# Memory's keys and values computed in the opening and kept in DRAM, with one joint norm between the mixer and the cross attention

**Trace summary.** The page is one execution under the profiler, slowest core; times in us unless marked ns, Lnnn a source line. Parts: engine busy times, 40 slices in busy tenths (PEclk is TensorE's granted clock), DMA queues, the critical chain, the costliest instruction groups (busy, mean ns, idle before and its releaser), DMA issues.

```text
span 2089.9 us, 31041 instructions
## 1 busy us (share of the span) xinstructions
PE 2050.8 (98%) x12730; PEld 1794.5 (86%) x12730; DVE 1489.5 (71%) x2127; ACT 852.3 (41%) x1226; POOL 47.3 (2%) x60
## 2 busy tenths in 40 slices
PE   7999999999999999999999999999999999999998
PEld 6889989888888778898999988787688888999897
DVE  7889858687635764585877777776566468769595
ACT  4223424422233672543343444566443434424243
POOL 3000000000000000000000000000030000000000
PEclk9999999999999999999999999999999999999999
DMA  9552222454424112232222232300233122222222
GB/s 375 189 200 101 101 101 102 168 214 181 181 91 141 57 52 95 74 108 101 101 101 101 101 122 101 141 30 33 73 109 121 41 81 111 101 101 100 101 101 111
DMA packets 37711, 241.06 MB, mean 115 GB/s; under 512 B 4774, under 2 KB 7078, under 8 KB 9832
## 3 DMA queue, kind: packets, MB, share of 16 engines
q1 hardware_dynamic: 36092, 234.72, 31.2%
q10 hardware_dynamic: 1516, 4.94, 0.6%
HBM read 230.73 MB, written 6.29 MB: 113 GB/s over the span
## 4 chain that ended last, share of the span: by engine, by line
PE 90%; DVE 6%; ACT 2%; issue 1%; DMA 1%; SPq 0%; POOL 0%; DVEq 0%; ACTq 0%
PE ps L722 88%; PE ps L1228 1%; DVE ada_acc L2588 1%; ACT w_hi L1650 1%; DVE w_lo L2387 1%; DMA ada_slot<-in_ada 0%; DVE w_lo L2970 0%; ACT square L1650 0%; DVE w_lo L2712 0%; ACT normed L1650 0%; DVE act_lo L2453 0%; DVE normed L2933 0%; DVE act L2933 0%; DMA normed<-unrot 0%; ACT act L1650 0%
## 5 line engine op out<-in xcount | busy, mean ns | idle before, releaser
L722 PE MATMUL ps<-act_hi,w_hi 128*128 128x512 f32 (+1 forms) x1616 | 572.8, 354 | 0.0
L722 PE MATMUL ps<-act_hi,w_lo 128*128 128x512 f32 (+1 forms) x1616 | 565.8, 350 | 0.0
L722 PE MATMUL ps<-act_lo,w_hi 128*128 128x512 f32 (+1 forms) x1616 | 558.3, 350 | 1.3 <-ACT act_hi L1650 0.9
L1650 ACT ACTIVATE w_hi<-raw 128x2048 fp32r<-128x2048 f32 (+3 forms) x206 | 339.7, 1654 | 285.2 <-PE ps L722 275.9
L722 PEld LDWEIGHTS ps<-act_hi,w_hi 128*128 128x128 f32 x1616 | 306.0, 189 | 42.0 <-issue 0.9
L722 PEld LDWEIGHTS ps<-act_lo,w_hi 128*128 128x128 f32 x1616 | 305.7, 189 | 40.7 <-DVE act_lo L3579 2.0
L722 PEld LDWEIGHTS ps<-act_hi,w_lo 128*128 128x128 f32 x1616 | 305.9, 189 | 40.1
L722 PE MATMUL ps<-hid_hi,w_hi 128*128 128x512 f32 (+1 forms) x680 | 260.6, 383 | 3.3 <-DVE hid_lo L2960 1.7
L722 PE MATMUL ps<-hid_lo,w_hi 128*128 128x512 f32 (+1 forms) x680 | 259.7, 382 | 0.0
L722 PE MATMUL ps<-hid_hi,w_lo 128*128 128x512 f32 (+1 forms) x680 | 259.5, 382 | 0.0
L2387 DVE TENSOR_TENSOR w_lo<-raw,w_hi 128x2048 fp32r<-128x2048 f32 x78 | 180.6, 2315 | 46.3 <-ACT w_hi L1650 45.8
(11 more groups left out here) (436 smaller groups left out, 3366.6 us busy)
## 6 DMA issues: line engine op xcount, KB each, us to landing
raw<-in_weights SPq DMA_DIRECT2D x176, 1024.0 KB, 4.8
ada_raw<-in_ada SPq DMA_DIRECT2D x14, 1024.0 KB, 4.9
conv_raw<-in_ada SPq DMA_DIRECT2D x12, 1024.0 KB, 4.9
ada_slot<-in_ada SPq DMA_DIRECT2D x6, 1024.0 KB, 14.4
zconv_raw<-in_ada SPq DMA_DIRECT2D x4, 1024.0 KB, 7.3
bias_rows<-biasrow SPq DMA_DIRECT2D x8, 320.0 KB, 17.0
x<-in_x SPq DMA_DIRECT2D x1, 2048.0 KB, 8.0
table<-bias_rows ACTq DMA_DIRECT2D x1, 2048.0 KB, 8.5
```

The lines of the kernel that those rows point to most:

```text
L722: return nc.tensor.matmul(out, lhsT, rhs, start=start, stop=stop)
L1650: return nc.scalar.activation(out, in_, func, **kw)
```

**Old kernel.**

| what | value |
|---|---|
| median of 3 runs | 2090.09 us |
| time of the profiled execution | 2091.94 us |
| its span in the profile | 2089.9 us |
| PE busy | 2050.8 us (98%) |
| DVE busy | 1489.5 us (71%) |
| ACT busy | 852.3 us (41%) |
| POOL busy | 47.3 us (2%) |
| chain that ended last | PE 90%, DVE 6%, ACT 2%, issue 1%, DMA 1% |
| HBM traffic | 113 GB/s over the span |

**Computes.**

```python
def second_block(x, mem, ...):
        h = rms_norm_2(x, mix_norm_pre[l])
        y = hybrid_mixer(h, rel_bias, ...)
        x = x + rms_norm_2(y, mix_norm_post[l])
        h = rms_norm_2(x, xattn_norm_pre[l])
        y = memory_cross_attention(h, rms_norm_2(mem, mem_norm[l]), w_xq[l], w_xkv[l], w_xo[l])
        x = x + rms_norm_2(y, xattn_norm_post[l])
        h = rms_norm_2(x, ffn_norm_pre[l])
        y = swiglu_ffn(h, w_gate_up[l], w_down[l])
        x = x + rms_norm_2(y, ffn_norm_post[l])

def memory_cross_attention(h, mem_n, w_xq, w_xkv, w_xo):
    q = (h @ w_xq).reshape(B, S, XATTN_HEADS, XATTN_HEAD_DIM) * (XATTN_HEAD_DIM ** -0.5)
    k, v = jnp.split(mem_n @ w_xkv, 2, axis=-1)
    ...
    p = jax.nn.softmax(jnp.einsum('bshd,bmhd->bhsm', q, k).astype(jnp.float32), axis=-1)
    o = jnp.einsum('bhsm,bmhd->bshd', p.astype(v.dtype), v).reshape(B, S, D_MODEL)
    return o @ w_xo
```

**Modification.** The eight memory blocks move from behind `out2` to the opening. There the memory is normed, its weights go through the same two slots (`raw`), and the products alternate with the `ada` blocks on VectorE; ScalarE copies them to `kv`, one transfer of 2 MB writes them to DRAM (`kept_kv`), and two transfers bring keys and values back near `out2`. Between `out2` and `xq` the joint norm of the `xo` stage is used, so `joint` becomes a function that is called twice, and `xq` starts as the last feed-forward layer does (`two_blocks`, `block_by_halves`). The eight bias rows are made once with eight partitions (2 matmuls for 32) and are spread to 128 partitions by a transfer from DRAM to DRAM. The diff, cut to its core:

```diff
@@ -641,20 +660,33 @@
                     .then_inc(ada_first_in[b], 16)
 
 
-            for u in range(2):
-                sp.dma_start(rel[64 * u:64 * u + 32, :], ten["rel"]).then_inc(rel_in, 16)
-            sp.dma_start(selector[64:97, :], ten["selector"]).then_inc(sel_in, 16)
+            def load_memory(q):
+                src = ten["weights"][bass.ds((MEMORY_AT + q) * BLOCK, BLOCK)]
+                sp.dma_start(raw[q % 2][:].rearrange("p t n -> p (t n)"),
+                             src.rearrange("(p n) -> p n", p=P)).then_inc(kv_in[q % 2], 16)
+
+            sp.dma_start(mem_raw[:], ten["mem"]).then_inc(mem_in, 16)
+            sp.dma_start(rel[0:32, :], ten["rel"]).then_inc(rel_in, 16)
+            load_memory(0)
+            sp.dma_start(ident, ten["consts"][:, 0:P]).then_inc(ident_in, 16)
             sp.dma_start(x[:], ten["x"]).then_inc(x_in, 16)
+            load_memory(1)
             load_first(0)
-            load_first(1)
-            sp.dma_start(ident, ten["consts"][:, 0:P]).then_inc(ident_in, 16)
-            for b in range(2, ADA_FIRST):
-                load_first(b)
+            sp.wait_ge(brow_copied, 1)
+            sp.dma_start(one_row, biasrow[:]).then_inc(brow_out, 16)
+            for q in range(2, MEMORY_BLOCKS):
+                sp.wait_ge(kv_low, 2 * q - 2)
+                load_memory(q)
+                load_first(q - 1)
+            load_first(ADA_FIRST - 1)
+            sp.wait_ge(kv_low, 2 * MEMORY_BLOCKS - 2)
             load(0, 0)
+            sp.wait_ge(kv_low, 2 * MEMORY_BLOCKS)
             load(0, 1)
-            sp.wait_ge(brow_copied, 8)
-            for h in range(8):
-                sp.dma_start(scratch[h], biasrow[h][:]).then_inc(brow_out, 16)
+            sp.wait_ge(kv_out, MEMORY_BLOCKS)
+            sp.dma_start(kept_kv, kv[:]).then_inc(kv_kept, 16)
+            sp.wait_ge(brow_out, 16)
+            sp.dma_start(scratch, one_row.unsqueeze(1).to_broadcast([8, P, NDIST])).then_inc(brow_spread, 16)
             next_load(1, 0)
             next_ada(ADA_FIRST, 0)
             next_ada(ADA_FIRST + 1, 1)
@@ -698,14 +730,17 @@
             for i, at in enumerate(STORED):
                 b = AT["kvc"] + i
                 next_load(b // 2, b % 2, AT["kvc"] + at)
-            with sp.Fori(AT["out2"] // 2, NB // 2 - 1) as p:
+            with sp.Fori(AT["out2"] // 2, AT["xq"] // 2) as p:
                 for k in range(2):
                     next_load(p, k)
+            with sp.Fori(AT["xq"] // 2, NX // 2 - 1) as p:
+                for k in range(2):
+                    next_load(p, k, 2 * p + k + MEMORY_BLOCKS)
             sp.wait_ge(x_kept, 16)
             sp.wait_ge(block_done, done(SEVEN[-1]))
             sp.dma_start(x[:, 0:6, :].rearrange("p t n -> p (t n)"), kept).then_inc(x_back, 16)
             for k in range(2):
-                next_load(NB // 2 - 1, k)
+                next_load(NX // 2 - 1, k, NB - 2 + k)
...
@@ -1335,33 +1373,66 @@
                 pe.wait_ge(filled, 1)
                 mm(ps[:, 6, k:k + 1], ones[:], ones[:, 0:1]).then_inc(block_done, 1)
 
-            pe.wait_ge(sel_in, 32)
+            pe.wait_ge(sel_in, 16)
             pe.wait_ge(relb_ready, 1)
-            for pair in range(4):
-                if pair >= 2:
-                    pe.wait_ge(brow_copied, 2 * pair - 2)
-                k = 4 * (pair % 2)
-                for first, end in ((0, S), (S, NDIST)):
+            for first, end in ((0, S), (S, NDIST)):
+                last = mm(ps[0:8, first // S, 0:end - first], rel[:], selector[:, first:end])
+            last.then_inc(brow_sum, 1)
+
+            pe.wait_ge(mem_added, 1)
+            for i in range(2):
+                last = mm(ps[:, 6, i:i + 1], mem_total[:, i * P:i * P + P], ones[:, 0:1])
+            last.then_inc(mem_summed, 1)
+            pe.wait_ge(ident_in, 16)
+            pe.wait_ge(mem_inverted, 1)
+            for i in range(2):
+                last = mm(ps[:, 6, MEM + i * P:MEM + i * P + P],
+                          rinv[:, NT + i:NT + i + 1].to_broadcast([P, P]), ident)
+            last.then_inc(mem_spread, 1)
+
+            def memory_block(q):
+
+                k = q % 2
+                if q == 0:
+                    pe.wait_ge(brow_copied, 1)
+                if q >= 2:
+                    pe.wait_ge(kv_out, q - 1)
+                for t in range(DT):
+                    if t in (0, 4):
+                        if q == 0:
+                            pe.wait_ge(mem_low, t // 4 + 1)
+                        pe.wait_ge(kv_low, 2 * q + t // 4 + 1)
                     for u in range(2):
-                        rows = slice(64 * u, 64 * u + 33)
-                        last = mm(ps[:, k + 2 * u + first // S, 0:end - first],
-                                  relb[rows, 2 * pair + u, :], selector[rows, first:end])
-                last.then_inc(brow_sum, 1)
-            pe.wait_ge(brow_copied, 8)
+                        out, cut = ps[:, 2 * k + u, 0:256], slice(u * P, u * P + P)
+                        if q < 4:
+                            mm(out, w_hi[k][:, t, cut], keys_hi[:, t, :], t == 0, False)
+                            mm(out, w_hi[k][:, t, cut], keys_lo[:, t, :], False, False)
+                            last = mm(out, kv_w_lo[:, t, cut], keys_hi[:, t, :], False, t == DT - 1)
+                        else:
+                            mm(out, keys_hi[:, t, cut], w_hi[k][:, t, :], t == 0, False)
+                            mm(out, keys_lo[:, t, cut], w_hi[k][:, t, :], False, False)
+                            last = mm(out, keys_hi[:, t, cut], kv_w_lo[:, t, :], False, t == DT - 1)
+                    if t in (3, 7):
+                        last.then_inc(kv_half, 1)
+
+            for q in range(3):
+                memory_block(q)
             begin_stats()
             pe.wait_ge(sq_ready, DT)
             add_columns(square[0])
             add_columns(square[1], stop=True).then_inc(ms_ready, 1)
-            ada_columns(0)
-            pe.wait_ge(ident_in, 16)
+            memory_block(3)
+            memory_block(4)
             pe.wait_ge(rinv_ready, 1)
             for i in range(NT):
                 last = mm(ps[:, 5, i * P:i * P + P], rinv[:, i:i + 1].to_broadcast([P, P]), ident)
             last.then_inc(rstd_ready, 1)
             norms[0] += 1
-            keep_warm(4 * WARM)
+            memory_block(5)
+            ada_columns(0)
+            memory_block(6)
             ada_columns(1)
-            keep_warm(5 * WARM)
+            memory_block(7)
             ffn(0, AT["ffn1"], 0)
 
 
@@ -1590,30 +1661,12 @@
             piece(b, 4, DT)
             piece(b + 1, 4, DT)
             wait(md, "m3")
-            stats(MEM // P)
             block_fm(b // 2 + 1, 0, [(mixed_hi, mixed_lo)] * 2, offset=4)
-            last_block(b + 3, mixed_hi, mixed_lo)
-            memory = [(mn_hi, mn_lo)] * 2
-
-            def sums_alone():
-                begin_stats()
-                end_sums()
-
-            for q in range(8):
-                b = AT["memk"] + q
-                if q < 4:
-                    block_fm(b // 2, b % 2, memory, (mem_ready, 0), n=MEM, offset=4,
-                             between=spread if q == 1 else None)
-                else:
-                    block_tm(b // 2, b % 2, mn_hi, mn_lo, tokens=2, offset=4,
-                             between=sums_alone if q == 4 else None)
-                if q == 0:
-                    end_sums()
-                if q == 4:
-                    spread()
-            with pe.Fori(0, 2) as i:
-                for k in range(2):
-                    block_fm(AT["xq"] // 2 + i, k, act, (act_ready, 44), offset=4)
+            last_block(b + 3, mixed_hi, mixed_lo, begin=begin_three_stats)
+            three_stats()
+            two_blocks(AT["xq"], 44, 4, rounded=32)
+            block_by_halves(AT["xq"] + 2, 4)
+            block_fm(AT["xq"] // 2 + 1, 1, act, offset=4)
             pe.wait_ge(block_used, used(AT["xq"] + 2))
 
...
+            def memory_high(q):
+                act.wait_ge(kv_in[q % 2], 16 * (q // 2 + 1))
+                if q >= 2:
+                    act.wait_ge(kv_half, 2 * q - 2)
+                fn(w_hi[q % 2][:], raw[q % 2][:]).then_inc(kv_hi, 1)
+
+            def memory_out(q):
+                act.wait_ge(kv_half, 2 * q + 2)
+                source = ps[:, 2 * (q % 2):2 * (q % 2) + 2, 0:256]
+                target = kv_keys[:, 2 * q:2 * q + 2, :] if q < 4 else kv_values[:, :, 256 * q - D:256 * q - D + 256]
+                fn(target, source).then_inc(kv_out, 1)
+
+            act.wait_ge(mem_in, 16)
+            fn(mem_sq[:], mem_raw[:], ACT.Square).then_inc(mem_squared, 1)
+            act.wait_ge(brow_sum, 1)
+            fn(biasrow[:], ps[0:8, 0:2, :].rearrange("p a n -> p (a n)")[:, 0:NDIST],
+               scale=-1.0).then_inc(brow_copied, 1)
+            memory_high(0)
+            act.wait_ge(mem_summed, 1)
```

(234 more changed lines are left out.)

319 lines of the change are left out of this document (86 added, 233 removed).

**After the run.** The edit cost 0.61% of the run time.

The changed kernel takes 2102.45 us (median, 2101.12 to 2105.33) for 2090.09 us before: a ratio of 1.0061, 95% interval 1.005 to 1.0073. It is 0.6% slower, where 1.2% faster was forecast. The spans of the two profiled executions, 2101.6 and 2089.9 us, differ by 11.7 us, and the traces say where that arises.

The account below looks back on a forecast made before the run. The prediction took TensorE to bound the late kernel and transfers the opening before the change. Its sum was 2090.1 - 56.5 (late part) + 30 (opening) + 1 (write and spread) = 2064.6, predicted as 2065 us, range 2052 to 2077.

Parts of the forecast that it names:

- the late part: Mixer's output projection to first query matmul: falls from 110.7 to 54 us, sized by the same structure before the last feed-forward layer.
- the length of the opening: Start to first feed-forward matmul: memory norm 20 us, eight blocks 48 us, ada wait 4 us; 72 for 41.6, plus 30.
- the term for the write and the spread: In the opening: the 2 MB write and 2.6 MB spread may delay the next weight block 0 to 4 us, plus 1.
- The late memory blocks are on the path and their 62.8 us go away: Late in the kernel: memory blocks hold TensorE 62.8 us, all on the path because the norms hide behind it.
- The opening is limited by transfers: Opening before the change: 375 GB/s at 94% of the DMA engines for 41.6 us; 9.4 MB more is 25 us.
- a lock step of 13 us a block over the single w_lo buffer: Opening: split and product serialise, 13 us per block for 6, opening ends at 128 us, time 2121; slower given chance 0.04.

**Why the kernel became slower, and where the prediction failed.**

The main cause of the measured outcome: the transfer that spreads the bias rows from DRAM to DRAM was issued on the queue of the weight loads just as the first feed-forward layer needed them. The next load's issue instruction took 9.26 us for 0.33, the third weight block came 22.5 us after its issue, VectorE's ada loads behind it came later still, and TensorE stood still for 11.7 us. With that transfer moved to a later place the kernel took 2089.33 us for 2102.45, the time of before (0.9996, 0.9986 to 1.0006); with it at the same moment but on ScalarE's queue it took 2091.92 us (1.0005 of before). The Trainium skill, DMA: Bandwidth & Descriptors, section Queues, rings and completion order, says that descriptors of one ring are consumed in order and that an engine takes turns between the queues' rings. Both runs fit that: loads behind the spread on its own queue were late, and loads on the other queue passed it. Why an issue instruction is held it does not explain.

Without this stall the rest of the change is a wash: the opening grows by 46 us, the late part shrinks by 47. The measured time is 38 us above the forecast of 2065: 16 of them lie in the length of the opening, 8 in the late part, 12 in the term for the write and the spread, 1.6 in the clock at the second joint norm. The first two ate nearly the whole forecast gain of 25.5 us, and the third made it a loss.

- "The late memory blocks are on the path and their 62.8 us go away": right. TensorE goes from the output projection to the queries without them, and the stretch up to the first query matmul fell from 110.7 to 60.5 us.
- "The late part falls to 54 us", by analogy with the output projection of the cross attention and the joint norm behind it: too low by 8 us (56.5 us forecast to be won, 48.5 measured). The wait itself was sized right, 12.6 us from the last product to the first query matmul, and 13 us in the analogue before. The base was wrong. I counted the analogue from 1675.3 us, but about 30 of its 192 products had already run inside the attention, some 7 us, and the mixer's projection holds 36 small matmuls of another norm (3.7 and 0.6 us) that the analogue lacks. The kernel before shows 47.9 us for the mixer's output projection and 43.7 for the analogue; I put the smaller number in the larger one's place.
- "The first feed-forward matmul at 72 us, plus 30": it came at 87.55, plus 46. The largest error of the sum. The start of the products at 20 us was nearly right (22.1). I gave eight blocks 6 us each, 48 us in all; seven took 49.2 us, because the column sums of the norm of x, of the ada accumulator and the spread of 1/rms share that stretch: 50 small matmuls beside the 336 products, each about as long as a product (115 ns), plus 21 matmuls at half the clock at the start and 1.4 us of waiting. (The trace counts an fp32 matmul twice: the bias rows are 2 in the code and 4 in the trace, for 16 and 32 before; so the 50 are 25 in the code.) Then came the wait for VectorE's last ada step, 4.7 us for the 4 I gave, column sums of 3.5 us that I left out, and the last block took 8.2 us, since the granted clock had fallen to 0.66 after that wait.
- "The opening is limited by transfers": no longer. They took 0.69 of the engines from 22.1 to 71.3 us. With four slots in place of two for the weights of memory no transfer was waited for, and the first feed-forward matmul stayed at 87.9 us. TensorE was busy for 28.00 of 28.00 us from 43 to 71 us. What filled TensorE's idle time at the old opening were fillers, 54 in the trace; the new work does not fit in their place, since the products need the memory's norm, which ends at 22 us, and are 44 us long (384 at 115 ns).
- "The write and the spread may delay the next weight block by 0 to 4 us: plus 1": this is the step that turned the sign. It measured plus 13: 11.7 us of waiting, and the half clock that followed. I counted bytes (4.7 MB at 375 GB/s, partly hidden) and did not ask what stands behind them on the same queue, nor that VectorE needs the ada loads too before it can split the next block. Nor does the spread run at that rate: issued late in the kernel and almost alone, it moved 204 GB/s at 0.51 of the engines' time. With only the third block's load put ahead of the store and the spread, the kernel took 2102.22 us: the ada loads were late in its place.
- The way I named for the other side, a lock step of 13 us a block over the single w_lo buffer, did not happen: blocks took 7.0 us. The time ended on the other side by a term that I had at 1 us.

Two of my own explanations fell too. The loop over two slots, if it limits at all, lay behind TensorE's own work: four slots changed nothing, and with the spread moved away and a third of the products left out the kernel took 2084.48 us, 6 us of the opening gained and not 15, with TensorE, VectorE and ScalarE each waiting for one another. And an earlier end of the opening is worth less than it seems while the queue is blocked and the layer starts at half the clock: with the last memory block put ahead of the ada sums, the layer began 4.3 us earlier, its third block only 2.1, and the kernel took 2100.8 us.

What stays open: the fixes were not run together, so whether the opening can be made shorter than what the late part wins was not shown. Nor is it known why the granted clock stayed at half for longer in the wait for the second joint norm than before.

**What to carry to other kernels.**

Ask of every transfer added to a queue which load is next behind it and when that one is needed: a transfer that nobody waits for can stall the kernel through the queue, and moving one load ahead of it only hands the delay to the next. Price it by the rate that this kind of transfer reaches, and not by the mean rate of the stage. Work moved into an engine's idle time brings its own start-up chain and joins the small matmuls that are already there; count instructions of that engine, not only the new bytes and the large products. When a stage is priced by a similar one, count the same instructions in both before taking its length.

**What the hardware showed that I had not expected.**

The issue of a 1 MB load took 9.26 us right behind the DRAM-to-DRAM transfer with a broadcast source (8 rows of 2560 bytes to 128 partitions each), 0.43 us behind the 2 MB store alone, and 0.57 us behind the store while the other queue had issued the broadcast. Meanwhile the transfer engines were half idle: 150 and 211 GB/s in the two stretches of 3 us from 94 to 100 us, for 300 and 429 GB/s in the same stretches with the spread moved away. That is the spread's own pace: issued late and almost alone, with no weight load held behind it, it moved 204 GB/s at 0.51 of the engines' time from 1271 to 1280 us. Whether another shape of the same transfer (the source is taken 8 x 128 x 640) would fill the other half, and why the issue blocks, was not tried.

In the joint norm, some tiny VectorE operations of 128x4 take 1.2 us in place of 0.16 while GpSimd splits weights. The timelines of DVE and POOL after:

```profile
1593.41 0.16 DVE L3525 TENSOR_TENSOR twosum<-rinv,ps 128x4 f32<-128x4 f32 x1
1593.60 0.16 DVE L3526 SCALAR_TENSOR_TENSOR twosum<-ps,twosum 128x4 f32<-128x4 f32 x1
1593.80 1.16 DVE L3528 TENSOR_TENSOR twosum<-twosum,rinv 128x4 f32<-128x4 f32 x1
1594.99 1.20 DVE L3529 TENSOR_TENSOR twosum<-twosum,bsum 128x4 f32<-128x4 f32 x1
1596.22 1.21 DVE L3530 TENSOR_SCALAR twosum<-twosum 128x4 f32<-128x4 f32 x1
```

```profile
1592.43 4.97 POOL L2394 TENSOR_TENSOR w_lo<-raw,w_hi 128x512 fp32r<-128x512 f32 x4 [764.08 <-ACT w_hi L1703]
```

The first two read PSUM and one SBUF operand and are not slowed; the next two read two SBUF operands, the last one SBUF operand alone. In the second joint norm of the same execution GpSimd's four instructions end at 1733.61 us, and the last operation, at 1733.66, takes 0.17 us. The Trainium skill, GPSIMD Engine Reference, section Specifications, says that VectorE operations with two SBUF inputs or in a two-port mode contend with GpSimd. The trace agrees for two SBUF inputs; in which mode the last operation ran it does not show. Each slowed operation takes about as long as one GpSimd instruction (4.97 us for four), on the chain of the norm.
